# HGRN gates of the prompt moved from the HGRN stage into the projection, and the memory tokens' keys and values moved from HGRN into RG-LRU

### Which function is being tuned?

```python
def _hgrn2(q_raw, f_raw, i_raw, g_raw, lb, gain, S0):
    ...
    q = jax.nn.silu(heads(q_raw)).astype(F32)
    z = heads(f_raw).astype(F32)
    lbh = lb.reshape(HGRN_HEADS, HEAD_DIM).astype(F32)
    log_f = jnp.logaddexp(jnp.log1p(-lbh) + jax.nn.log_sigmoid(z), jnp.log(jnp.maximum(lbh, LB_FLOOR)))
    k = (1.0 - lbh) * jax.nn.sigmoid(-z)
    o, S = _gla_chunked(q, k, heads(i_raw).astype(F32), log_f, S0.astype(F32))
    o = _rms(o, gain.reshape(HGRN_HEADS, HEAD_DIM)).reshape(B, L, GROUP_W)
    return o.astype(q_raw.dtype) * jax.nn.silu(g_raw), S

def _mem_kv(mem, W, l):
    m = _rms(mem, W['g_mem'][l])
    return (m @ W['xa_wkv'][l]).reshape(mem.shape[0], mem.shape[1], 2, XA_HEADS, XA_HEAD_DIM)
```

### What was edited?

The projection computes the gates of the q, f and g rows of the prompt on each tile of 128 x 512 after its eviction, in place, and stores the gated tile two units later; the running sum b goes to a new scratch tensor. HGRN loads b and the gated rows, has four buffers of each, and no gate code. ScalarE's list in HGRN has the decays of chunk j + 1 right behind the key copy of chunk j, where it had those of chunk j + 2 behind the output copy. The memory tokens' work stands in RG-LRU, with one bank pair for its transposes in place of two.

```diff
+            def store_gated(u):
...
+                sp.wait_ge(gated, gate_use[u] + 1)
+                sp.dma_start(S["feat"][row:row + P, at:at + TB], f[:, n % 4, :]).then_inc(f_stored[n % 4], 16)
+                if u in forget_use:
+                    sp.dma_start(S["hgrn_b"][row - R_HF:row - R_HF + P, at:at + TB], gb[:, forget_use[u] % 2, :]
+                                 ).then_inc(b_stored[forget_use[u] % 2], 16)
...
+            def gate_first(u):
+
+                t = gt[:, gate_use[u] % 3, :]
+                step(s.activation(t, f[:, f_use[u] % 4, :], ACT.Abs))
+                step(s.activation(t, t, ACT.Exp, scale=-1.0))
+                s.activation(t, t, ACT.Ln, bias=1.0).then_inc(gate_ln, 1)
+
+            def gate_second(u):
+
+                t, x_ = gt[:, gate_use[u] % 3, :], f[:, f_use[u] % 4, :]
+                act.wait_ge(gate_log, gate_use[u] + 1)
+                if u in forget_use:
+                    step(s.activation(x_, x_, ACT.Abs))
+                    step(s.activation(x_, x_, ACT.Exp, scale=-1.0))
+                    s.activation(x_, x_, ACT.Ln, bias=1.0)
+                s.activation(t, t, ACT.Exp).then_inc(gate_sig, 1)
...
                 out(u)
+                if u in gate_use:
+                    act.wait_ge(out_done, u + 1)
+                    if gate_use[u] >= 3:
+                        act.wait_ge(gated, gate_use[u] - 2)
+                    gate_first(u)
+                if u and u - 1 in gate_use:
+                    gate_second(u - 1)
...
+            def gate_logs(u):
+
+                t, x_ = gt[:, gate_use[u] % 3, :], f[:, f_use[u] % 4, :]
+                dve.wait_ge(gate_ln, gate_use[u] + 1)
+                last = v.scalar_tensor_tensor(out=t, in0=x_, scalar=0.0, in1=t, op0=ALU.min, op1=ALU.subtract)
...
+            def gate_finish(u):
+
+                t, x_, c = gt[:, gate_use[u] % 3, :], f[:, f_use[u] % 4, :], units[u][3] % 2
+                dve.wait_ge(gate_sig, gate_use[u] + 1)
+                if u in forget_use:
...
+                    last = v.tensor_tensor_scan(bb, once[:], bb, 0.0, ALU.mult, ALU.add)
+                elif units[u][1] == 4:
+                    last = v.scalar_tensor_tensor(out=x_, in0=x_, scalar=g_hgrn[:, c:c + 1], in1=t, op0=ALU.mult, op1=ALU.mult)
+                else:
+                    last = v.tensor_tensor(x_, x_, t, ALU.mult)
+                last.then_inc(gated, 1)
...
-            memory.norms(act)
-            gate_forget(0)
             gate_decay(0)
             decays(0)
-            decays(1)
-            memory.copies(act)
             for j in range(NCH):
                 k, jj = j // PER, j % PER
                 act.wait_ge(kd_turned, j + 1)
                 if j >= 2:
                     act.wait_ge(updated, j - 1)
                 s.activation(kdT[:, j % 2, :], p_t[:, 0:2 * P], ACT.Copy).then_inc(kd_out, 1)
+                decays(j + 1)
                 if jj == 0 and k:
                     square(k - 1)
                 if k:
                     log_sums(k - 1, jj)
-                if jj == 0:
-                    gate_sigmoids(k + 1)
+                if jj == 2:
+                    gate_decay(k + 1)
                 act.wait_ge(o_done, j + 1)
                 if jj == 0 and k >= 2:
                     act.wait_ge(o_stored, 16 * (k - 1))
                 s.activation(o[:, k % 2, :, jj * P:(jj + 1) * P], p_o, ACT.Copy).then_inc(o_out, 1)
-                if jj == 1:
-                    gate_forget(k + 1)
-                if jj == 2:
-                    gate_decay(k + 1)
-                decays(j + 2)
...
+            memory.load(sp)
+            memory.store(sp)
             for c in range(2):
                 sp.wait_ge(y_done, c + 1)
...
+                memory.turn(pe, c)
+            memory.product(pe)
+            pe.wait_ge(memory.out, 2)
             pe.wait_ge(fin_ready, 2)
...
+            memory.norms(act)
             for c in range(2):
                 act.wait_ge(g_loaded[c], 16)
                 s.activation(h[:, c, :], gate[:, c, :], ACT.Square, scale=0.044715 ** 0.5).then_inc(squared, 1)
...
+            memory.copies(act)
             act.wait_ge(fin_turned, 1)
...
+                if c == 0:
+                    memory.normalise(dve)
             for c in range(2):
                 dve.wait_ge(squared, c + 1)
                 v.scalar_tensor_tensor(out=h[:, c, :], in0=h[:, c, :], scalar=1.0, in1=gate[:, c, :], op0=ALU.add,
                                        op1=ALU.mult).then_inc(cubed, 1)
+                memory.take(dve, c)
```

More of the change, by code:

```diff
@@ L254, in stage_project @@
         xn = r.sb("xn", [P, 2, D])
-        squares = r.sb("squares", [P, D])
         ss, lnss, rstd = r.sb("ss", [P, 2]), r.sb("lnss", [P, 2]), r.sb("rstd", [P, 2])
@@ L268, in stage_project @@
         sm = r.sb("sm", [16, 2, TB])
+        gt, gb, once = r.sb("gt", [P, 3, TB]), r.sb("gb", [P, 2, TB]), r.sb("once", [P, TB])
+        low, g_hgrn = r.sb("low", [P, 2]), r.sb("g_hgrn", [P, 2])
+        lb = {n: r.sb("lb_" + n, [P, 2]) for n in ("shift", "exp", "inv", "soft", "lb", "one_minus", "floored", "ln_om",
+                                                   "ln_lb")}
         p_turn = r.ps("turn", [P, KC * P])
@@ L282, in stage_project @@
         sm_stored = r.sems("sm_stored", 2)
+        bounds_loaded, bounds_dve, bounds_act, bound_steps = (r.sem(n) for n in (
+            "bounds_loaded", "bounds_dve", "bounds_act", "bound_steps"))
+        gate_ln, gate_log, gate_sig, gated = (r.sem(n) for n in ("gate_ln", "gate_log", "gate_sig", "gated"))
+        b_stored = r.sems("b_stored", 2)
+        g_act, g_dve = r.sem("gate_steps_act"), r.sem("gate_steps_dve")
         block = r.block()
@@ L319, in stage_project @@
         fs_store_n = {u: {0: 2, 1: 2, 2: 4, 3: 4, 4: 4, 5: 4}[units[u][1]] for u in fs_use}
+        gate_use = {}
+        for u, (hf, g, kind, a, b) in enumerate(units):
+            if kind == "feat" and (g == 3 or (g == 4 and a < 2)):
+                gate_use[u] = len(gate_use)
+        forget_use = {}
+        for u in gate_use:
+            if PROJ_ROWS[units[u][1]][units[u][3]][0] in (R_HF, R_HF + P):
+                forget_use[u] = len(forget_use)
         def stored_before(use, per, u, ring):
@@ L372, in _ @@
             sp.dma_start(gain[:], I["norms"][0].rearrange("(c p) -> p c", p=P), allow_slow_non_contiguous=True).then_inc(consts, 16)
+            sp.dma_start(low[:], I["hgrn_lower"].rearrange("(c p) -> p c", p=P),
+                         allow_slow_non_contiguous=True).then_inc(bounds_loaded, 16)
+            sp.dma_start(g_hgrn[:], I["g_mix"][GW:2 * GW].rearrange("(c p) -> p c", p=P),
+                         allow_slow_non_contiguous=True).then_inc(bounds_loaded, 16)
             for to, c0, m in ((0, C_FF, 4), (4, C_NG, 12)):
@@ L398, in store_turned @@
                         sp.dma_start(S["feat"][row:row + m, L:T], fs[0:m, k, n, :]).then_inc(fs_stored[k], 16)
+            def store_gated(u):
+                hf, g, kind, a, b = units[u]
+                n, row = f_use[u], PROJ_ROWS[g][a][0]
+                at = hf * HALF + b * TB
+                sp.wait_ge(gated, gate_use[u] + 1)
[3 more added lines that the diff above has]
+                                 ).then_inc(b_stored[forget_use[u] % 2], 16)
             for u, (hf, g, kind, a, b) in enumerate(units):
                 sp.wait_ge(out_done, u + 1)
+                if u >= 2 and u - 2 in gate_use:
+                    store_gated(u - 2)
                 if kind == "tok":
@@ L409, in _ @@
                         sp.dma_start(O["nsa_kv_p"][at:at + P, :], zt[:, 256:512]).then_inc(done, 16)
-                elif kind == "feat":
+                elif kind == "feat" and u not in gate_use:
                     n = f_use[u]
@@ L415, in _ @@
                     sp.dma_start(S["feat"][row:row + m, at:at + TB], f[0:m, n % 4, :]).then_inc(f_stored[n % 4], 16)
+                elif u in gate_use:
+                    pass
                 elif kind == "small":
@@ L430, in _ @@
                     store_turned(u - 1)
+            for k in range(2):
+                sp.wait_ge(b_stored[k], 16 * len(range(k, len(forget_use), 2)))
             for k in range(3):
@@ L452, in norm @@
                     act.wait_ge(xn_done, n - 1)
+                    act.wait_ge(turned, n - 1)
                 k = slice(n % 2, n % 2 + 1)
-                s.activation(squares[0:rows, :], x[0:rows, n % 3, :], ACT.Square, accum_out=ss[0:rows, k]).then_inc(ss_done, 1)
+                s.activation(xn[0:rows, n % 2, :], x[0:rows, n % 3, :], ACT.Square, accum_out=ss[0:rows, k]).then_inc(ss_done, 1)
                 act.wait_ge(ss_done, n + 1)
@@ L504, in out @@
                                  scale=PROJ_ROWS[g][0][1] if g in PROJ_ROWS else 1.0).then_inc(out_done, 1)
+            step = Steps(act, g_act)
+            def gate_first(u):
[11 more added lines that the diff above has]
+                s.activation(t, t, ACT.Exp).then_inc(gate_sig, 1)
```

(159 more changed lines are left out.)

### Where does the old version spend its time?

The page is one execution under the profiler, slowest core; times in us unless marked ns, Lnnn a source line. Parts: engine busy times, 40 slices in busy tenths (PEclk is TensorE's granted clock), DMA queues, the critical chain, the costliest instruction groups (busy, mean ns, idle before and its releaser), DMA issues. The chain is left out here.

```text
span 4479.9 us, 50005 instructions
## 1 busy us (share of the span) xinstructions
PE 3783.5 (84%) x18532; PEld 2698.6 (60%) x18532; DVE 1957.2 (44%) x2980; ACT 1492.7 (33%) x2439; POOL 589.5 (13%) x908
## 2 busy tenths in 40 slices
PE   8999965899996755486759976769999999999997
PEld 6778853555564543252424444458788788788775
DVE  4122135877764776431323224633443443443333
ACT  3122123344444544221112213422432442343242
POOL 2001001254555000113010100000000000000000
PEclk9999975999998767676779987889999999999999
DMA  4233222211112001546053211642343233332222
GB/s 148 89 99 116 81 58 61 58 46 32 43 29 81 27 25 55 188 148 187 10 179 103 95 46 50 246 137 94 108 136 99 104 126 114 103 119 94 76 75 78
DMA packets 260784, 421.46 MB, mean 94 GB/s; under 512 B 48292, under 2 KB 150035, under 8 KB 259091
## 3 DMA queue, kind: packets, MB, share of 16 engines
q1 hardware_dynamic: 216054, 293.06, 20.4%
q0 software_dynamic: 35248, 119.86, 8.2%
q10 hardware_dynamic: 9248, 5.46, 0.4%
HBM read 335.89 MB, written 84.50 MB: 94 GB/s over the span
## 5 line engine op out<-in xcount | busy, mean ns | idle before, releaser
L3195 DVE TENSOR_TENSOR ff_wl<-ff_w_raw,ff_w 128x2048 fp32r<-128x2048 f32 x128 | 293.4, 2293 | 309.5 <-ACT ff_w L3083 308.6
L2987 PE MATMUL ff_p<-ff_h,ff_wl 128*128 128x512 f32 x1024 | 402.8, 393 | 30.2 <-DVE ff_wl L3195 23.0
L3048 PE MATMUL ff_p<-ff_w,ff_yl 128*128 128x512 f32 x1024 | 404.5, 395 | 12.2 <-DVE ff_yl L3205 9.6
L3048 PE MATMUL ff_p<-ff_wl,ff_yh 128*128 128x512 f32 x1024 | 401.2, 392 | 0.0
L3048 PE MATMUL ff_p<-ff_w,ff_yh 128*128 128x512 f32 x1024 | 401.1, 392 | 0.0
L2987 PE MATMUL ff_p<-ff_hl,ff_w 128*128 128x512 f32 x1024 | 400.5, 391 | 0.0
L2987 PE MATMUL ff_p<-ff_h,ff_w 128*128 128x512 f32 x1024 | 400.4, 391 | 0.0
L1490 ACT ACTIVATE att_e<-att_p 128x512 f32<-128x512 f32 (+3 forms) x432 | 205.5, 509 | 309.1 <-PE att_p L1378 306.8
L3083 ACT ACTIVATE ff_w<-ff_w_raw 128x2048 fp32r<-128x2048 f32 x128 | 244.6, 1911 | 150.2 <-PE ff_p L3048 113.0
L1542 DVE TENSOR_REDUCE att_mx<-att_p 128x1 f32<-128x512 f32 (+3 forms) x432 | 229.9, 572 | 85.1 <-PE att_p L1409 60.4
L3205 DVE TENSOR_TENSOR ff_yl<-ff_y,ff_yh 128x512 fp32r<-128x512 f32 x256 | 171.5, 689 | 202.1 <-ACT ff_yh L3097 202.0
(11 more groups left out here) (725 smaller groups left out, 7084.6 us busy)
## 6 DMA issues: line engine op xcount, KB each, us to landing
ff_w_raw<-in_w_ff SPq DMA_DIRECT2D x128, 1024.0 KB, 5.3
att_raw<-scratch_feat SPq DMA_DIRECT2D x72, 256.0 KB, 4.1
scratch_feat<-proj_f SPq DMA_DIRECT2D x68, 256.0 KB, 2.0
smp_fox_kv<-in_cache_fox_kv SPq DMA_DIRECT2D x64, 256.0 KB, 5.5
smp_fox_kv<-in_cache_fox_kv POOLq DMA_DIRECT2D x64, 256.0 KB, 5.8
proj_w_raw<-in_w_in POOLq DMA_DIRECT2D x24, 512.0 KB, 4.0
proj_w_raw<-in_w_in POOLq DMA_DIRECT2D x40, 256.0 KB, 4.0
proj_x<-in_x_prompt POOLq DMA_DIRECT2D x16, 512.0 KB, 4.4
```

The lines of the kernel that those rows point to most:

```text
L2987: last = mm(p[:, bank, :], lhs(a, c), b[:, c, :], start=(c == 0 and a is wl), stop=(c == KC - 1 and a is w and b is h))
L3048: last = mm(bank, a[:, v % NY, cols], b[:, U % 2, o:o + 512], start=(q == 0 and s == 0 and a is yl), stop=(q == UB - 1 and s == 3 and a is ...
L3195: v_.tensor_tensor(wl[:, U % 2, :], w_raw[:, U % 2, :], w[:, U % 2, :].bitcast(F32), ALU.subtract).then_inc(w_lo, 1)
```

### How long did it take before?

| what | value |
|---|---|
| time before, median of 3 runs | 4471.16 us (4461.92 to 4482.54) |
| the profiled execution, its span | 4479.9 us |
| PE busy in the span | 3783.5 us (84%) |
| DVE busy | 1957.2 us (44%) |
| ACT busy | 1492.7 us (33%) |
| bytes moved by DMA | 421.46 MB, mean 94 GB/s |

### What was predicted before the run?

HGRN was taken as a chain across VectorE, ScalarE and TensorE, the projection as TensorE-busy, RG-LRU as a chain of loads, VectorE and ScalarE. 4471 - 33 - 73 + 3 + 10 = 4378 us, range 4345 to 4415.

### What happened to the run time?

New time over old: 0.9768, so faster.

The change makes the kernel faster: 4368.32 us (median of 4 runs, 4361.03 to 4374.68) against 4466.54 us, a ratio of 0.9768 with a 95% interval of 0.9749 to 0.9787.

A forecast was written before the change was run, and what follows sets the result against it.

The forecast's parts named there:

- The head of HGRN: HGRN prelude, up to the first chunk: without gates and memory tokens' work 10 us are left, about 33 us go.
- The body: HGRN from chunk 0's output on: 17.2 us per chunk falls to 11, 12 x 6 = 73 us saved.
- 11 throughout: HGRN body: every chunk was expected to take 11 us, like the last three, where no gates are made.
- The projection: Projection stage: the gates' some 72 us on ScalarE and about as much on VectorE hide behind TensorE; 3 us added.
- The reason given: Projection: a tile has about 9.4 us of matmuls and four banks before TensorE must wait, so the gates hide.
- RG-LRU: RG-LRU stage: taking on the memory tokens, with 3 MB more loads and waits in both engines' order, adds 10 us.
- The way to the slower side: Projection: gates' exchange stops TensorE 5 us per tile, 120 us, time about 4498 us; slower by over 0.5% has chance 0.04.

### Why was the prediction right, and which of its steps were not?

The main cause of the measured gain, 98 us by the medians, is that the gates of the next block left the HGRN stage. There they stood in ScalarE's and VectorE's lists between the work of one chunk and the next, and TensorE waited 74.7 us in the body (the stretch from the first chunk's output to the last) for ScalarE's copy of the transposed keys. With the gates moved alone, HGRN became 66.8 us shorter and the kernel took 4404.0 us against 4471.7; that wait fell to 16.8 us. How much of that wait was ScalarE's share of the gates and how much VectorE's was not separated. With the gates gone, moving the memory tokens out of the stage's head gave another 26.9 us, and the turned order of ScalarE (the next chunk's decays behind the key copy, no longer ahead of it) 12.6: with each of these put back alone the stage was longer by that much.

Point by point:

- The head of HGRN was to lose 33 us up to the first chunk. It lost 34.6 to the first key copy and 31.4 to the first output. The prediction read the first gates as the start of that chain and did not divide the 33; the runs show two chains side by side. With the gates moved alone the first key copy came only 5.0 us earlier than before, because the memory tokens' transposes and product, some 27 us of TensorE's records, still stood ahead. With the memory tokens put back into the changed kernel it came 29.5 us later. But in the kernel before, the first chunk's factors on VectorE were ready just 3.4 us before TensorE was free for them, so moving the memory tokens with the gates left in place would have given about that much (an estimate from those 3.4 us; it was not run). Both had to go.
- The body was to go from 17.2 to 11 us for a chunk, 73 us in all, because the last three gaps between outputs, with no gates to make, already took 11.1. It lost 74.9 and the mean is 11.0. That the number fits so well is in part luck, as those three gaps lack more than the gates: the last has no decays of a following chunk either. With the gates moved alone the first twelve gaps take 12.3 us each and the last three 10.8, and the body loses 60.2 us; the turned order gave 12.7 of the rest. After the change the first twelve take 11.3 and the last three 9.9. "11 throughout" does not hold one by one: the gaps run between 7.6 and 16.9 us (the last section says why).
- The projection was to hide the gates for 3 us. It hid them at no cost: its last eviction starts at 604.49 us with them and at 604.57 without. ScalarE's 72.5 us are the 72 forecast; VectorE took 58.5 where about as much as ScalarE's had been put. The reason given had a wrong size: a tile does not have 9.4 us of matmuls. That was 24 records of 0.39 us, and records of matmuls overlap. Two neighbouring evictions of the kernel before start at 566.49 and 571.93 us, so a tile takes 5.44. A forget tile's eviction and seven passes, about 8 x 0.6 = 4.8 us, with a weight copy of 0.8 to 1.0, is longer than that. It hid because four banks let ScalarE fall behind and catch up in lighter units: after an eviction on time at 498.22 us one came at 512.12, 3.0 us behind the beat of 5.44, and the one at 519.98 was on time again. The Trainium skill, "Perfetto Trace Analysis", section "Tensor Engine Instruction", says that the end of a matmul's record is estimated from its size and a delay and not observed; the rows fit that, with 9.4 us of records in 5.44 us.
- RG-LRU was to pay 10 us and paid 2.1 between the two profiled executions; over the six kernels traced it took 83.7 and 83.8 us with the memory tokens and 81.6, 79.3, 80.4 and 78.4 without, so 3.8 in the mean. This is the term that was mis-sized: the forecast time, 4378 us, was 9.7 above the measured 4368.3, and the 6 to 8 us by which this term was too large, with the projection's 3, cover that. For HGRN 106 us were forecast and 106.2 measured. The waits came as feared: ScalarE waited 9.0 us for the memory tokens' rows, and its first sigmoid started 25.8 us into the stage, where it had been 20.6. But VectorE ends this stage, and in the kernel before it idled 2.7, 1.6, 3.1 and 1.6 us between its products in the second half. After the change 0.2 us of these four idle times are left, ahead of the last: they took up most of the delay.
- The way to the slower side, gates that stop TensorE in the projection by 5 us for each tile, did not come: the next stage's table load on ScalarE, the first after the projection, starts between 611.2 and 612.3 us in the five kernels traced that have the change or a part of it, and at 611.0 before; the kernel without gates in the projection is among the five, at 611.2.

### What carries over to other kernels?

In a stage where no engine is full, look for the engine whose list holds work for later ahead of what the next engine waits for now, and move that work to a stage in which the same engine idles; a stretch of the same trace that lacks the work gives its price, if it lacks nothing else. Turning the order without taking the work away moves much of the wait: alone it cut the wait for one copy by 40.6 us and lengthened another by 15.5. Where two chains hold back the same start, as the gates and the memory tokens did here, taking away one shows little until the other goes too: 5.0 us, and then 29.5. In the stage that takes the work over, charge for what the engine that ends it can't absorb, not for every wait that the others gain.

### What did the runs show of the hardware?

In HGRN after the change the gaps between the outputs of successive chunks alternate, from 7.6 to 16.9 us, and TensorE's granted clock alternates with them. Windows of five successive chunks (start:end, length, busy us and count of TensorE, its weight loads, VectorE, ScalarE and GpSimd, granted clock, DMA share, GB/s):

```profile
1451.00:1461.00 10.00, 7.64 (x146) 6.81 (x146) 9.15 (x29) 4.91 (x5) 0.00 (x0) 1.00 0.02 3
1461.00:1473.00 12.00, 11.56 (x142) 10.83 (x142) 9.73 (x32) 5.15 (x4) 0.00 (x0) 0.58 0.01 1
1473.00:1483.50 10.50, 8.40 (x157) 7.30 (x154) 9.59 (x31) 4.95 (x5) 0.00 (x0) 0.99 0.10 28
1483.50:1498.00 14.50, 13.94 (x148) 12.01 (x147) 11.06 (x36) 5.62 (x5) 0.00 (x0) 0.53 0.06 19
1498.00:1507.00 9.00, 8.38 (x150) 7.08 (x148) 7.02 (x24) 4.94 (x6) 0.00 (x0) 1.00 0.01 2
```

And TensorE's timeline at the start of the fourth of these chunks and, behind the dots, in the fifth:

```profile
1483.29 0.68 PE L2193 MATMUL hgrn_p_t<-ident,hgrn_ex 128*128 128x128 f32 x2 [2.10 <-DVE hgrn_qe L2099]
1483.90 1.23 PE L2159 MATMUL hgrn_p_d<-hgrn_z 64*128 64x128 f32 x8
1484.92 6.08 PE L2162 MATMUL hgrn_p_a<-hgrn_qe,hgrn_ke 64*128 64x64 f32 x56
...
1498.96 3.24 PE L2162 MATMUL hgrn_p_a<-hgrn_qe,hgrn_ke 64*128 64x64 f32 x56
```

After an idle time of 2.10 us, in which TensorE waited for VectorE's factors, the same 56 matmuls took 6.08 us, and 3.24 in the next chunk: the levels of 1.2 and 2.4 GHz. In these five, a fast chunk ends early, TensorE waits for the factors (2.55 us ahead of the second, 2.10 ahead of the fourth), and the next one runs at the lower clock; it ends late, its successor's factors are made by then, and the clock is back at 0.99 or 1.00 for that one. In the ten gaps behind these, five of 8.8 us at a clock of 1.00 stand between longer ones of 11.9 to 14.7 us at 0.77 to 0.86, and there the clock is only a part: in the gap of 14.6 us from 1527.69 on, TensorE is busy 2.5 us longer than in a short one and idle 3.3 us longer. The Trainium skill, "TensorE: Matmul & The Clock Gate", section "HAM oscillation — how this bites in real kernels", describes bursts of matmuls that fall back to the lower clock at each wait for a DMA between them. The trace agrees in part: the wait here is for VectorE, and the clock fell behind the waits of 2.55 and 2.10 us, in every other chunk, with 1.00, 0.58, 0.99, 0.53 and 1.00 in the five. So a faster TensorE doesn't keep its speed in this loop. What a chunk would take if the clock held was not tried.
